# A fused two-block kernel: the feed-forward's entry norm, its factor moved behind the gate products

## The chip, the cores and the metric

The program runs on one core of a Trainium2 chip. The metric is the device time of one execution in microseconds (us). The kernel before took 909.75, 910.03 and 911.93 us in three runs, a median of 910.03 us. One more execution was recorded by the hardware profiler: 909.35 us, of which the page shows a span of 907.6 us from the first to the last instruction.

## What is computed

A residual stream x of 256 tokens by 1024 numbers passes three layers, each a mixer and a feed-forward. The change lies at the last feed-forward:

```
x = x + rms_norm_2(mix, attn_post_norm[l])
h = rms_norm_2(x, ffn_pre_norm[l])
f = (jax.nn.silu(h @ w_gate[l]) * (h @ w_up[l])) @ w_down[l]
x = x + rms_norm_2(f, ffn_post_norm[l])
```

rms_norm divides every token's row by the root of its mean square (plus 1e-6) and multiplies with a row of gains. silu(z) is z * sigmoid(z), which the kernel forms as 0.5 * z * (1 + tanh(z / 2)). All values are f32; w_gate and w_up are 1024 x 2816, w_down is 2816 x 1024.

## The kernel before

Tokens are two tiles of 128. A product in f32 is made of three in a rounded form: every weight piece (128 x 2048 numbers, 1 MB) is loaded into `raw`, rounded to `w_hi` by POOL or ACT, and its remainder `w_lo` is formed by DVE (L812 for a whole piece, L826 for halves, both an operation on two SBUF tensors); TensorE (PE) multiplies high by high, high by low and low by high. Every engine runs its instructions in the order in which the program writes them and waits on named semaphores. There is no planner; the order is written by hand.

Between a mixer's output product and the next feed-forward stands a *boundary*, numbered s = 1 to 5. At it PE finishes tile 0, then tile 1 in two halves of 512 columns; ACT sums squares (L1600); POOL turns the sums into factors (L647 adds, L648 takes the power -0.5); DVE multiplies with gains (L857), adds to x (L905) and forms the normed rows (L915); PE turns those (L2087) so that ACT and DVE can write them as `act_hl`; and the first feed-forward block runs by tile in `wide_by_tile`: 32 matmuls for tile 0, the turns of tile 1, 32 matmuls for tile 1, then 32 of the low parts of both.

There are two forms. Boundaries 2, 4 and 5 use `boundary`: for each tile first the post-norm's factor, then x, then the squares of x, then the pre-norm's factor, then the normed rows. Boundaries 1 and 3 use `boundary_later`: the pre-norm's own factor is left out of the rows and made up for behind the squared relu of those layers, so that no row waits for the sum of squares of the new x; there tile 1 is written as the sum of two terms (one by the output with both gains, one by the old x, L882 and L893), x itself is updated after that (L898), its squares come last, and POOL's `next_eps` (L655 to L658) turns them into the number that the next norm needs. In these boundaries tile 1's rows are turned in halves within the work on tile 0 (`halves_between`).

The feed-forward here has 11 blocks of 256 hidden columns. For a block PE computes gate and up into four banks, DVE adds their two parts (L1528, gate first, then up), ACT takes tanh of half the gate sum (L2060), DVE forms (1 + tanh) * gate and times up (L1532, L1533), ACT and DVE write high and low of the result (L2064, L1537), and PE multiplies it with w_down after the next block's gate and up.

Ahead of boundary 5 stands an attention. Its last steps on POOL scale eight tiles (`od`, L778); on DVE each head pair's row maxima, reciprocals and weights (L1414 to L1439) are followed by turns on PE.

Of the kernel before, what the change touches and what calls it, by code (L numbers as in the profile page):

```python
# [34 lines left out]
ALU = mybir.AluOpType  # L35
# [147 lines left out]
def two_blocks(nc, a, out):  # L183

    with ExitStack() as ctx:
# [111 lines left out]
        ssx = st[:, 160:164]  # L297
        rs_post, rs_pre = st[:, 150:152], st[:, 152:154]
        eps_next = st[:, 168:170]
        SCALE_LATER = (1, 3)  # L300
        junk = AR(0, M, D)
        gain_rows = AR(2048, P, p=KD)
        post_1, pre_1 = AR(4608, D), AR(7176, D)
        both_gains = (gain[0][:, :], AR(8200, D))
        gain_col = st[:, 176:176 + KD]
        eps4 = st[:, 184:188]
        first_row = AR(5432, M, P)
# [147 lines left out]
        with nc.Block() as block:  # L455
# [146 lines left out]
            def _(gp):  # L602
# [64 lines left out]
                def boundary(s, last):  # L667

                    hi_until(last + 1)
                    eps = [eps_next[:, m:m + 1] if s - 1 in SCALE_LATER else EPS for m in range(M)]  # L670
                    row_rsqrt(rs_post, ssh, 0, eps[0])
                    if s in SCALE_LATER:
                        row_rsqrt(rs_post, ssh, 1, eps[1])
                        next_eps(0)
                        next_eps(1)
                        cursor[0] = last + 5
                        gp.wait_ge(S("w_hi"), cursor[0])
                        return
                    all_normed = 4 * s + (2 if s >= 3 else 0)
                    row_rsqrt(rs_pre, ssx, 0)  # L680
                    gp.wait_ge(S("normed"), all_normed - 2)
                    if s == 4:
                        cursor[0] = last + 3
                        gp.wait_ge(S("w_hi"), cursor[0])
                        hi_until(last + 3)
                        row_rsqrt(rs_post, ssh, 1, eps[1])
                        row_rsqrt(rs_pre, ssx, 1)
                    else:
                        hi_until(last + 2)
                        row_rsqrt(rs_post, ssh, 1, eps[1])  # L690
                        row_rsqrt(rs_pre, ssx, 1)
                        cursor[0] = min(last + 4, FIRST["ffn"] + 2) + 1
                        gp.wait_ge(S("w_hi"), cursor[0])
# [83 lines left out]
                for i in range(8):  # L777
                    ins = gp.tensor_scalar(od[:, i, :], od[:, i, :], rs8[:, i:i + 1], None, ALU.mult)  # L778
                ins.then_inc(S("o_normed"), 1)
                cursor[0] = FIRST["w_out_2"] + 4  # L780
                gp.wait_ge(S("w_hi"), cursor[0])
                f0 = FIRST["ffn"]
# [11 lines left out]
                                         ALU.mult, ALU.add).then_inc(S("w_hi"), 1)  # L794
                cursor[0] = f0 + 3 * (FF_BLOCKS - 1)
                hi_until(N_PIECES)
                row_rsqrt(rs_post, ssh, 0)
                row_rsqrt(rs_post, ssh, 1)


            @block.vector
            def _(dve):
# [713 lines left out]
                pair_low_2(2)  # L1516
                lo_until(n + 19)
                pair_low_2(3)
                boundary(5, FIRST["ffn"] - 1)


                f0 = FIRST["ffn"]
# [1 line left out]
                def silu_gate(i):  # L1524
                    for j in range(2):
                        dve.wait_ge(S("ff_half"), 2 * i + j + 1)
                        dst = (gsum, usum)[j]
                        tt(dst, ps[:, UP + 2 * j:UP + 2 * j + 2, 0:T], htmp[:, 2 * j:2 * j + 2, :], ALU.add)\  # L1528
                            .then_inc(S("ff_sum"), 1)
                    dve.wait_ge(S("ff_tanh"), i + 1)  # L1530

                    link(stt(gsum, esum, 1.0, gsum, ALU.add, ALU.mult))  # L1532
                    tt(hb[:, 0:2, :], gsum, usum, ALU.mult).then_inc(S("ff_hidden"), 1)  # L1533
# [4 lines left out]
                        .then_inc(S("ff_lo"), 1)  # L1538

                lo_until(f0 + 2)  # L1540
                silu_gate(0)
                lo_until(f0 + 3)
                ff_lo(0)
# [21 lines left out]
            def _(act):  # L1565
# [68 lines left out]
                def boundary_later(s, last):  # L1634
                    post_square(0, 0, last)
                    post_square(0, 1, last)
                    post_square(1, 0, last)
                    hi(last + 2)
                    high_tile(0, TURN_BANK[s])
                    post_square(1, 1, last)  # L1640
                    x_squares(s, 0)
                    high_tile(1, TURN_BANK[s])
                    hi(last + 3)
                    hi(last + 4)
                    x_squares(s, 1)
                    act.wait_ge(S("ssq"), squares[0])

# [393 lines left out]
                pair_out(DH + 2, "att_out", 6, 6)  # L2041
                hi(n + 19)
                pair_out(DH + 3, "att_out", 7, 7)
                boundary(5, FIRST["ffn"] - 1)
                f0 = FIRST["ffn"]

                def gate_half(i, turn):
                    for j in range(2):
                        if j == 0:
                            act.wait_ge(S("front_out"), 2 * MLP_BLOCKS + i + 1)  # L2050
                        else:
                            piece_done(f0 + 1 if turn is None else f0 + 3, 0 if turn is None else turn, 3)
                        if turn is not None:
                            act.wait_ge(S("ff_sum"), 2 * i - 1 + j)
                        f(htmp[:, 2 * j:2 * j + 2, :], ps[:, UP + 2 * j:UP + 2 * j + 2, T:2 * T], ACT.Copy)\  # L2055
                            .then_inc(S("ff_half"), 1)
                    act.wait_ge(S("ff_sum"), 2 * i + 1)
                    if turn is not None:
                        act.wait_ge(S("ff_hidden"), i)
                    f(esum, gsum, ACT.Tanh, scale=0.5).then_inc(S("ff_tanh"), 1)  # L2060

                def ff_hi(i, dst=hl2):
                    act.wait_ge(S("ff_hidden"), i + 1)
# [17 lines left out]
            def _(pe):  # L2081
# [118 lines left out]
                def by_tile(v, m):  # L2200
                    return v.rearrange("p (a t) -> p a t", a=2)[:, :, m * P:(m + 1) * P]

                def wide_by_tile(n, turn_bank, out=False, halves_between=False):

                    def low_part(piece_, toks, cs):

# [5 lines left out]
                        return ins  # L2212

                    for m in range(M):
                        if m == 1 and halves_between:
                            turn_half(turn_bank, 1, 1)
                        elif m == 1:
                            turn_m(turn_bank, 1)
                            keep_warm(turn_bank, 4)
                        for h in range(2):  # L2220
                            pe.wait_ge(S("w_hi"), n + h + 1)
                            wh = pv_hl(w_hi, n + h)
                            for kk in range(4):
                                if halves_between and (m, h, kk) == (0, 1, 2):
                                    turn_half(turn_bank, 1, 0)
                                tile_lows(m, 4 * h + kk)
                                for c in range(4):
                                    ins = mm(by_tile(ps[:, UP + c, :], m), wh[:, kk, c * P:(c + 1) * P],
                                             by_tile(act_hl[:, 4 * h + kk, :], m), m == 0 and h == 0 and kk == 0, False)
                    arrived(n)  # L2230
                    arrived(n + 1)
                    for c in range(4):
# [190 lines left out]

                def mlp(n0, s):
                    blocks = MLP_BLOCKS * s
                    wide_by_tile(n0, ACC, out=True, halves_between=True)
                    lows[0] += TILE_LOWS


# [435 lines left out]
                        wide(n + h, UP, 4 * h, act_hl, h == 0, h == 1, 4, 512, i, per,  # L2865
                             read=free if h == 0 else None, out=h == 1)

                wide_by_tile(f0, ACC, out=True)
                gate_up(f0 + 2, 0, 0)
                pe.wait_ge(S("ff_lo"), 1)  # L2870
                tall(f0 + 4, ACC, hl2, 0, True, False, 2, 1024)
                with pe.Fori(1, FF_BLOCKS - 2) as i:
# [37 lines left out]
```

## Time and profile before

| | us |
|---|---|
| median of three runs | 910.03 |
| the profiled execution, own time | 909.35 |
| its span | 907.6 |
| TensorE busy in the span | 890.9 (98%) |
| DVE busy | 688.7 (76%) |
| POOL busy | 289.4 (32%) |
| ACT busy | 284.5 (31%) |

The page gives busy time by engine, the share of the chain that ended last by engine (TensorE 89% of the span, DVE 5%), and the granted clock of TensorE, which is full in all forty slices. The timeline lists instructions by start and length; what stands in brackets is the time that the engine idled before and who released it. A row with a count (x32) holds that many instructions in a row.

### The profile page before, as it was taken

Reading aid. Unit: us, or ns where it says so; the run is one execution under the profiler, and the core shown is the slowest. Engines: PE = TensorE matmul, PEld = TensorE weight load, DVE = VectorE, ACT = ScalarE, POOL = GpSimd, SP = SyncE. Lnnn points to the kernel's source line nnn. Section 1 sums busy time; section 2 is a strip of 40 time slices with the busy share of each in tenths; the row PEclk is TensorE's granted clock in tenths of the full one; section 3 lists DMA queues with packets and bytes.
Section 4 is the critical chain, followed back from the end, with each engine's and each line's share of the span. In section 5 each row is a group of like instructions: output and inputs, shape, how many; then the busy total and the mean of one; then the engine's idle time right before and its main releaser. Section 6 shows DMA issues by size and latency. Waiting matters only on the chain.

```text
span 907.6 us, 12926 instructions
## 1 busy us (share of the span) xinstructions
PE 890.9 (98%) x4866; PEld 748.5 (82%) x4866; DVE 688.7 (76%) x719; ACT 284.5 (31%) x564; POOL 289.4 (32%) x195
## 2 busy tenths in 40 slices
PE   8999999999999999999999999999999899999997
PEld 7987798888887787798888888888867788888885
DVE  6889888777777876888777776778886687776774
ACT  3638271111112510363111111544794421111112
POOL 6410123444434431222444443120030253333331
PEclk9999999999999999999999999999999999999999
DMA  8860636555567355137555565376305066656541
GB/s 285 328 232 1 232 99 233 194 196 196 196 226 261 104 209 192 54 105 264 186 185 185 185 232 187 101 247 218 132 2 184 29 206 212 199 175 200 185 162 47
DMA packets 82408, 160.30 MB, mean 177 GB/s; under 512 B 5096, under 2 KB 40698, under 8 KB 82368
## 3 DMA queue, kind: packets, MB, share of 16 engines
q1 hardware_dynamic: 82208, 159.68, 51.7%
q8 instruction: 27, 0.44, 0.2%
q10 hardware_dynamic: 160, 0.07, 0.0%
q14 instruction: 13, 0.11, 0.0%
HBM read 158.68 MB, written 1.05 MB: 176 GB/s over the span
## 4 chain that ended last, share of the span: by engine, by line
PE 89%; DVE 5%; ACT 2%; DMA 2%; issue 1%; POOL 1%; DVEq 0%; POOLq 0%; SPq 0%; ACTq 0%
PE ps L2083 86%; PE ps L2087 3%; DMA raw<-in_odd_w_pw 2%; DVE w_lo L1010 1%; DVE w_lo L812 1%; ACT arena L1600 1%; DVE arena L1439 0%; POOL w_hi L611 0%; POOL st L648 0%; DVE x_res L905 0%; DVE act_hl L1020 0%; ACT arena L1773 0%; POOL st L647 0%; DVE st L1415 0%; DVE nrm L915 0%
## 5 line engine op out<-in xcount | busy, mean ns | idle before, releaser
L812 DVE TENSOR_TENSOR w_lo<-raw,w_hi 128x2048 fp32r<-128x2048 f32 (+2 forms) x138 | 316.0, 2312 | 35.7 <-POOL w_hi L793 21.8
L2083 PE MATMUL ps<-act_hl,w_hi 128*128 128x512 f32 (+1 forms) x1088 | 240.9, 367 | 1.1 <-DVE arena L1050 0.3
L2083 PEld LDWEIGHTS ps<-act_hl,w_hi 128*128 128x128 f32 x1088 | 182.4, 189 | 31.2 <-issue 1.1
L2083 PE MATMUL ps<-w_hi,hl 128*128 128x512 f32 (+2 forms) x680 | 186.6, 384 | 0.6 <-DVE w_lo L812 0.6
L2083 PE MATMUL ps<-w_hi,act_hl 128*128 128x512 f32 (+3 forms) x656 | 181.0, 381 | 0.8 <-DVE act_hl L844 0.4
L626 POOL TENSOR_SCALAR w_hi<-raw 128x2048 fp32r<-128x2048 f32 x48 | 120.0, 2501 | 148.2 <-PE ps L2083 134.1
L2083 PEld LDWEIGHTS ps<-w_hi,hl 128*128 128x128 f32 (+1 forms) x680 | 125.7, 189 | 24.1 <-issue 0.8
L2083 PEld LDWEIGHTS ps<-w_hi,act_hl 128*128 128x128 f32 x656 | 118.5, 188 | 25.5 <-issue 3.4
L2083 PEld LDWEIGHTS ps<-act_hl,w_lo 128*128 128x128 f32 x960 | 129.1, 191 | 8.9 <-DVE w_lo L1010 0.7
L2083 PE MATMUL ps<-act_hl,w_lo 128*128 128x256 f32 x960 | 132.4, 283 | 0.6 <-DVE w_lo L1010 0.6
L2083 PE MATMUL ps<-w_lo,hl 128*128 128x512 f32 (+1 forms) x356 | 108.3, 378 | 0.0
L2083 PE MATMUL ps<-w_lo,act_hl 128*128 128x512 f32 (+1 forms) x328 | 104.9, 378 | 0.0
L611 POOL TENSOR_SCALAR w_hi<-raw 128x2048 fp32r<-128x2048 f32 (+3 forms) x24 | 49.7, 2073 | 143.2 <-PE ps L2083 118.0
L1593 ACT ACTIVATE w_hi<-raw 128x2048 fp32r<-128x2048 f32 (+3 forms) x44 | 82.3, 1869 | 31.6 <-PE ps L2083 13.4
L793 POOL TENSOR_SCALAR w_hi<-raw 128x2048 fp32r<-128x2048 f32 x27 | 55.7, 2064 | 96.8 <-PE ps L2083 92.8
L2083 PEld LDWEIGHTS ps<-w_lo,hl 128*128 128x128 f32 (+1 forms) x356 | 65.3, 185 | 12.7
L1220 DVE TENSOR_TENSOR hl<-arena,hl 128x512 fp32r<-128x512 f32 x28 | 52.9, 1894 | 28.6 <-ACT hl L1825 28.6
L2083 PEld LDWEIGHTS ps<-w_lo,act_hl 128*128 128x128 f32 x328 | 59.7, 188 | 10.9
L1817 ACT ACTIVATE arena<-ps 128x512 f32<-128x512 f32 x32 | 19.2, 599 | 127.3 <-PE ps L2083 123.0
L1210 DVE TENSOR_TENSOR arena<-ps,arena 128x512 f32<-128x512 f32 x32 | 22.1, 691 | 43.4 <-ACT arena L1817 43.4
L1825 ACT ACTIVATE hl<-arena 128x512 fp32r<-128x512 f32 x28 | 17.8, 635 | 117.3 <-PE ps L2083 117.3
L2055 ACT ACTIVATE arena<-ps 128x512 f32<-128x512 f32 x22 | 13.2, 599 | 99.3 <-PE ps L2083 99.3
(232 smaller groups left out, 789.4 us busy)
## 6 DMA issues: line engine op xcount, KB each, us to landing
raw<-in_mlp_w SPq DMA_DIRECT2D x64, 1024.0 KB, 5.3
raw<-in_w_gate SPq DMA_DIRECT2D x22, 512.0 KB, 4.0
raw<-in_w_up SPq DMA_DIRECT2D x22, 512.0 KB, 4.9
raw<-in_w_down SPq DMA_DIRECT2D x11, 1024.0 KB, 5.0
raw<-in_odd_w_pw SPq DMA_DIRECT2D x16, 512.0 KB, 6.1
raw<-in_w_in SPq DMA_DIRECT2D x8, 1024.0 KB, 7.0
raw<-in_even_w_in SPq DMA_DIRECT2D x4, 1024.0 KB, 9.3
raw<-in_even_w_out SPq DMA_DIRECT2D x4, 1024.0 KB, 7.4
```

What stands on the lines that cost most here:

```text
L611: gp.tensor_scalar(w_hi[slot_of(n)][:, 0:w], raw[slot_of(n)][:, 0:w], 1.0, 0.0, ALU.mult, ALU.add).then_inc(S("w_hi"), 1)
L626: gp.tensor_scalar(w_hi[slot_of(n)][:, :], raw[slot_of(n)][:, :], 1.0, 0.0, ALU.mult, ALU.add).then_inc(S("w_hi"), 1)
L793: gp.tensor_scalar(w_hi[slot_of(q)][:, :], raw[slot_of(q)][:, :], 1.0, 0.0, ALU.mult, ALU.add).then_inc(S("w_hi"), 1)
L812: tt(w_lo[slot_of(n)][:, 0:w], raw[slot_of(n)][:, 0:w], w_hi[slot_of(n)][:, 0:w].bitcast(F32), ALU.subtract).then_inc(S("w_split"), 1)
L1210: tt(htmp[:, c, :], ps[:, UP + 2 * j:UP + 2 * j + 2, 0:T], htmp[:, c, :], ALU.add)\
L1220: tt(dst[:, c, T:2 * T], hb[:, c, :], dst[:, c, 0:T].bitcast(F32), ALU.subtract)\
L1593: f(w_hi[slot_of(n)][:, 0:w], raw[slot_of(n)][:, 0:w], ACT.Copy).then_inc(S("w_hi"), 1)
L1817: f(htmp[:, 2 * j:2 * j + 2, :], ps[:, UP + 2 * j:UP + 2 * j + 2, T:2 * T], ACT.Copy)\
L1825: f(dst[:, 2 * j:2 * j + 2, 0:T], hb[:, 2 * j:2 * j + 2, :], ACT.Copy).then_inc(S("hid_hi"), 1)
L2055: f(htmp[:, 2 * j:2 * j + 2, :], ps[:, UP + 2 * j:UP + 2 * j + 2, T:2 * T], ACT.Copy)\
L2083: return pe.matmul(o, l, r, start=start, stop=stop, skip_group_check=True)
L2087: return pe.transpose(o, src, ident[0:src.shape[0], 0:src.shape[0]])
```

## The change

Boundary 5 becomes one of the later form, in three parts.

The rows: boundary 5 uses `boundary_later`. `both_gains` gets a third row (gains 9 and 10 multiplied, on POOL after the scaling of `od`), and all `wide_by_tile` now turn tile 1 in halves, so the four warming matmuls that stood behind the turns at boundary 5 go. Piece `FIRST["ffn"] + 1` is rounded by ACT instead of POOL.

The factor: after `next_eps` POOL takes the power of each tile's mean square (`ff_factor`). PE spreads the two columns over all partitions with two small matmuls, in `wide_by_tile` behind the high parts and ahead of the low parts, and waits there for `factor`. ACT copies the spread row to `factor_row`.

The gate: DVE multiplies the gate sum with `factor_row` into `esum`, and tanh is taken of that, in place. The gate and up sums that are multiplied stay without the factor, and the last norm gets `eps_next` in place of the constant.

```diff
-        SCALE_LATER = (1, 3)
+        SCALE_LATER = (1, 3, 5)
-        post_1, pre_1 = AR(4608, D), AR(7176, D)
-        both_gains = (gain[0][:, :], AR(8200, D))
+        post_1, pre_1 = AR(4608, D), AR(7168, D)
+        both_gains = (gain[0][:, :], AR(8200, D), AR(8192, D))
+        ff_factor, factor_row = st[:, 188:190], AR(3584, T)
...
                     if s in SCALE_LATER:
                         row_rsqrt(rs_post, ssh, 1, eps[1])
-                        next_eps(0)
-                        next_eps(1)
-                        cursor[0] = last + 5
+                        for m in range(M):
+                            next_eps(m)
+                            if s == 5:
+                                gp.tensor_tensor(ff_factor[:, m:m + 1], ssx[:, 2 * m:2 * m + 1], mhalf[:, 0:1], ALU.pow)\
+                                    .then_inc(S("factor"), 1)
+                        cursor[0] = last + (4 if s == 5 else 5)
...
                 ins.then_inc(S("o_normed"), 1)
+                gains_product(2, 9)
...
-                row_rsqrt(rs_post, ssh, 0)
-                row_rsqrt(rs_post, ssh, 1)
+                for m in range(M):
+                    row_rsqrt(rs_post, ssh, m, eps_next[:, m:m + 1])
...
-                boundary(5, FIRST["ffn"] - 1)
+                boundary_later(5, FIRST["ffn"] - 1)
...
                             .then_inc(S("ff_sum"), 1)
+                        if j == 0:
+                            dve.wait_ge(S("ff_sum"), 2 * i + 1)
+                            tt(esum, gsum, factor_row.unsqueeze(1).to_broadcast([P, 2, T]), ALU.mult)\
+                                .then_inc(S("ff_arg"), 1)
...
                 lo_until(f0 + 2)
+                dve.wait_ge(S("factor_row"), 1)
                 silu_gate(0)
...
-                    hi(last + 4)
+                    if s < 5:
+                        hi(last + 4)
                     x_squares(s, 1)
...
                 f0 = FIRST["ffn"]
+                act.wait_ge(S("spread"), 1)
+                f(factor_row, ps[:, ACC, 0:T], ACT.Copy).then_inc(S("factor_row"), 1)
...
-                    act.wait_ge(S("ff_sum"), 2 * i + 1)
-                    if turn is not None:
-                        act.wait_ge(S("ff_hidden"), i)
-                    f(esum, gsum, ACT.Tanh, scale=0.5).then_inc(S("ff_tanh"), 1)
+                    act.wait_ge(S("ff_arg"), i + 1)
+                    f(esum, esum, ACT.Tanh, scale=0.5).then_inc(S("ff_tanh"), 1)
...
+                def spread_factor():
+
+                    for m in range(M):
+                        pe.wait_ge(S("factor"), m + 1)
+                        ins = mm(ps[:, ACC, m * P:(m + 1) * P], ff_factor[:, m:m + 1].to_broadcast([P, P]), ident, True, True)
+                    ins.then_inc(S("spread"), 1)
...
-                        if m == 1 and halves_between:
+                        if m == 1:
                             turn_half(turn_bank, 1, 1)
-                        elif m == 1:
-                            turn_m(turn_bank, 1)
-                            keep_warm(turn_bank, 4)
...
+                    if factor_behind:
+                        spread_factor()
                     arrived(n)
...
-                wide_by_tile(f0, ACC, out=True)
+                wide_by_tile(f0, ACC, out=True, factor_behind=True)
                 gate_up(f0 + 2, 0, 0)
+                pe.wait_ge(S("factor_row"), 1)
                 pe.wait_ge(S("ff_lo"), 1)
```

TensorE at the feed-forward's entry, before (`nrm` are the rows to be turned, `act_hl` the block's input, `mask_neg` the warming matmuls):

```order
L2083 MATMUL ps<-act_hl,w_hi 128x2x128 x32
L2087 MATMUL ps<-cst,nrm 128x128 x8
L2083 MATMUL ps<-mask_neg,mask_id 128x512 x4
L2083 MATMUL ps<-act_hl,w_hi 128x2x128 x32
L2083 MATMUL ps<-act_hl,w_lo 128x256 x32
```

And now, with the two spreading matmuls (`st` holds the factors):

```order
L2094 MATMUL ps<-act_hl,w_hi 128x2x128 x24
L2098 MATMUL ps<-cst,nrm 128x128 x4
L2094 MATMUL ps<-act_hl,w_hi 128x2x128 x8
L2098 MATMUL ps<-cst,nrm 128x128 x4
L2094 MATMUL ps<-act_hl,w_hi 128x2x128 x32
L2094 MATMUL ps<-cst,st 128x128 x2
L2094 MATMUL ps<-act_hl,w_lo 128x256 x32
```

The turns moved into tile 0's work, the warming matmuls are gone, and the only new instructions stand ahead of the 32 low parts.

POOL from the scaling of `od` to the feed-forward's loop, now (L665 is the product of gains, L612 a piece's rounding, L678 the power that gives `factor`; before, L665, L656 to L659 and L678 were not here, and a second rounding and its wait stood in the middle):

```order
L782 TENSOR_SCALAR arena<-arena,st 128x128 x7
L665 TENSOR_TENSOR arena<-gain 128x1024 [waits gain2,gain1]
L612 TENSOR_SCALAR w_hi<-raw 128x2048 [waits pe_piece,landed0,w_hi]
...
L649 TENSOR_TENSOR st<-st 128x1 [waits pool_step]
L656 TENSOR_SCALAR st<-st 128x1 [waits ssq]
L657 TENSOR_TENSOR st<-st 128x1 [waits pool_step]
L658 TENSOR_TENSOR st<-st 128x1 [waits pool_step]
L659 TENSOR_SCALAR st<-st 128x1 [waits pool_step]
L678 TENSOR_TENSOR st<-st 128x1 [waits pool_step]
L789 UNCONDITIONAL_BRANCH [waits w_hi]
```

For each tile the factor's power comes fifth, behind the four steps of `next_eps`.

## Rows read from the trace of the kernel before

**Rows 1.** The page, part 1: busy us, share of the span and instructions
```profile
PE 890.9 (98%) x4866; PEld 748.5 (82%) x4866; DVE 688.7 (76%) x719; ACT 284.5 (31%) x564; POOL 289.4 (32%) x195
```

**Rows 2.** The waits of TensorE: who was waited for, us in total, times, longest
```profile
PE ps L2087 <- DVE nrm L915: 3.2, 3, 2.3
```

**Rows 3.** Timeline of TensorE at boundary 5: start us, length us, engine, line, operation
```profile
718.88 1.32 PE L2087 MATMUL ps<-cst,nrm 128*128 128x128 f32 x8 [2.33 <-DVE nrm L915]
720.04 1.03 PE L2083 MATMUL ps<-mask_neg,mask_id 128*128 128x512 bf16 x4
...
728.78 2.00 PE L2083 MATMUL ps<-act_hl,w_hi 128*128 128x512 f32 x8
...
740.79 0.70 PE L2083 MATMUL ps<-w_hi,hl 128*128 128x512 f32 x2 [0.60 <-DVE w_lo L812]
```

**Rows 4.** Timeline of DVE: the first gain product at boundaries 3 and 5
```profile
385.37 1.41 DVE L857 TENSOR_TENSOR nrm<-ps,gain 128x512 f32<-128x512 f32 x2 [0.95 <-PE ps L2083]
...
703.40 1.41 DVE L857 TENSOR_TENSOR nrm<-ps,gain 128x512 f32<-128x512 f32 x2 [4.60 <-PE ps L2083]
```

**Rows 5.** Timeline of TensorE at boundary 3, low parts and next block
```profile
403.11 4.00 PE L2083 MATMUL ps<-act_hl,w_lo 128*128 128x256 f32 x32
406.95 2.00 PE L2083 MATMUL ps<-act_hl,w_hi 128*128 128x512 f32 x8
```

**Rows 6.** Timeline of DVE and POOL at the end of boundary 3
```profile
401.97 1.41 DVE L898 SCALAR_TENSOR_TENSOR x_res<-arena,st,x_res 128x512 f32<-128x512 f32 x2
403.29 2.29 DVE L812 TENSOR_TENSOR w_lo<-raw,w_hi 128x2048 fp32r<-128x2048 f32 x1
...
404.95 0.79 POOL L655 TENSOR_SCALAR st<-st 128x1 f32<-128x1 f32 x1 [6.49 <-ACT arena L1600]
...
406.38 0.27 POOL L658 TENSOR_SCALAR st<-st 128x1 f32<-128x1 f32 x1
```

**Rows 7.** Timeline of DVE and POOL at boundary 5: new x, then its factor
```profile
714.61 1.42 DVE L905 SCALAR_TENSOR_TENSOR x_res<-nrm,st,x_res 128x512 f32<-128x512 f32 x2 [0.42 <-POOL st L648]
...
716.88 0.45 POOL L647 TENSOR_SCALAR st<-st 128x1 f32<-128x1 f32 x1 [2.38 <-ACT arena L1600]
717.41 0.56 POOL L648 TENSOR_TENSOR st<-st 128x1 f32<-128x1 f32 x1
```

**Rows 8.** Timeline of TensorE, early: four matmuls of the spreading kind
```profile
33.39 0.61 PE L2083 MATMUL ps<-cst,st 128*128 128x128 f32 x4
```

**Rows 9.** Timelines of POOL, DVE and TensorE in the attention; first, an earlier gains product
```profile
376.42 2.40 POOL L664 TENSOR_TENSOR arena<-gain 128x1024 f32<-128x1024 f32 x1 [9.49 <-DVE arena L1314]
...
666.31 0.85 POOL L765 TENSOR_TENSOR bc<-nrm,bc 128x120 f32<-128x120 f32 x2 [1.03 <-ACT nrm L2018]
672.87 4.93 POOL L778 TENSOR_SCALAR arena<-arena,st 128x128 f32<-128x128 f32 x8
...
666.78 0.40 DVE L1435 TENSOR_TENSOR st<-st,gates 128x4 f32<-128x4 f32 x1
...
679.22 0.16 DVE L1435 TENSOR_TENSOR st<-st,gates 128x4 f32<-128x4 f32 x1
...
680.48 0.87 PE L2087 MATMUL ps<-cst,arena 128*128 128x128 f32 x6 [0.60 <-DVE arena L1439]
```

**Rows 10.** Timelines of DVE and TensorE, third block of the feed-forward
```profile
758.90 1.37 DVE L1532 SCALAR_TENSOR_TENSOR arena<-arena 128x512 f32<-128x512 f32 x1
...
763.88 1.86 DVE L1537 SCALAR_TENSOR_TENSOR hl<-arena,hl 128x512 fp32r<-128x512 f32 x1 [0.67 <-ACT hl L2064]
...
774.08 0.63 PE L2083 MATMUL ps<-w_hi,hl 128*128 128x512 f32 x2
```

**Rows 11.** Timeline of TensorE: the first matmuls of all, and the last
```profile
1.14 3.86 PE L2083 MATMUL ps<-mask_neg,mask_id 128*128 128x512 bf16 x10 [1.14 <-POOL mask_neg L638]
...
901.41 0.39 PE L2083 MATMUL ps<-w_hi,act_hl 128*128 128x512 f32 x1
```

**Rows 12.** Windows after that: width, busy us by engine, granted clock, DMA
```profile
905.40:905.60 0.20, 0.00 (x0) 0.00 (x0) 0.00 (x0) 0.00 (x0) 0.00 (x0) 0.50 0.91 348
```

More of the change, by code:

```diff
@@ L2043, in _ @@
                 pair_out(DH + 3, "att_out", 7, 7)
-                boundary(5, FIRST["ffn"] - 1)
+                boundary_later(5, FIRST["ffn"] - 1)
                 f0 = FIRST["ffn"]
+                act.wait_ge(S("spread"), 1)
+                f(factor_row, ps[:, ACC, 0:T], ACT.Copy).then_inc(S("factor_row"), 1)
                 def gate_half(i, turn):
@@ L2201, in by_tile, with wide_by_tile @@
                     return v.rearrange("p (a t) -> p a t", a=2)[:, :, m * P:(m + 1) * P]
-                def wide_by_tile(n, turn_bank, out=False, halves_between=False):
+                def spread_factor():
[3 more added lines that the diff above has]
+                    ins.then_inc(S("spread"), 1)
+                def wide_by_tile(n, turn_bank, out=False, factor_behind=False):
                     def low_part(piece_, toks, cs):
@@ L2223, in wide_by_tile @@
                             for kk in range(4):
-                                if halves_between and (m, h, kk) == (0, 1, 2):
+                                if (m, h, kk) == (0, 1, 2):
                                     turn_half(turn_bank, 1, 0)
@@ L2425, in mlp @@
                     blocks = MLP_BLOCKS * s
-                    wide_by_tile(n0, ACC, out=True, halves_between=True)
+                    wide_by_tile(n0, ACC, out=True)
                     lows[0] += TILE_LOWS
```

## The prediction

> **What bounds the kernel now.** I read the busy line first: TensorE works 98% of the span [rows 1], so time can only come from what TensorE waits for, or from work taken off it. The waits of TensorE come next: the largest entry is 3.2 us for the normed rows (L915), of which one wait is 2.3 us [rows 2]. The timeline puts that one at boundary 5, the feed-forward's entry: TensorE has done tile 0's 32 matmuls and sits idle for 2.33 us until tile 1's rows are normed; then come the turns, four warming matmuls of 1.03 us in all, tile 1's 32 matmuls and the low parts, and block 2 starts at 728.78 [rows 3]. A last short wait of 0.60 us follows at the first down product (740.79, same rows). Then I looked for a stretch of this kernel that already does what the change will do: boundary 3 has the later form with the same 32 + 32 + 32 matmuls, so its rows serve as the model.
>
> **The entry, step by step.** I count from the first gain product on DVE, which starts when TensorE finishes tile 0 of the mixer's output, to the first matmul of block 2. Before: 728.78 - 703.40 = 25.38 us [rows 3, 4]. Boundary 3: 406.95 - 385.37 = 21.58 us [rows 4, 5]. The later form by itself is thus worth 3.80 us: the wait of 2.33, the warming matmuls of about 1.0, and some 0.5 of turns that no longer trail DVE.
>
> Now the added wait. The spreading matmuls stand between high and low parts. In boundary 3's clock the low parts start at 403.11 [rows 5], so that is when TensorE reaches the wait for `factor`. Tile 0's factor is there; tile 1's comes last in a long chain, and nothing behind the wait on TensorE can pass it: all 32 low parts are queued there. The chain: DVE makes the new x of tile 1 from 401.97 and goes straight on to the remainder of a weight piece, which ends at 403.29 + 2.29 = 405.58; POOL's first step starts at 404.95, takes 0.79 and ends at 405.74, just behind DVE's operation; the four steps end at 406.38 + 0.27 = 406.65 [rows 6]. At boundary 5 ACT rounds one piece less ahead of the squares, so they come earlier: POOL started 716.88 - 714.61 = 2.27 us after DVE began the new x [rows 7], here 401.97 + 2.27 = 404.24. But then DVE is in the middle of that remainder. POOL's short first step was stretched until DVE's ended in the model, so I let it end at the same 405.74. Behind the four steps the power takes 0.56 with a gap of 0.08 [rows 7]: 406.65 + 0.64 = 407.29. With 0.05 for TensorE to notice and about 0.1 for the second spreading matmul (four take 0.61 [rows 8]) the low parts start at 407.45 instead of 403.11: a wait of 4.34 us. Entry in all: 21.58 + 4.34 - 25.38 = **+0.54 us**.
>
> Bounds of this term. If POOL is not held by DVE, its first step takes 0.27 like the last one, the rest of the four 406.65 - 405.74 = 0.91, the power 0.64: 404.24 + 1.82 = 406.06, a wait of 3.10 and a term of -0.70. If one more step is held for another 0.5 (0.79 against 0.27 [rows 6]), it is +1.0. I take +0.54, since boundary 3 shows the same DVE operation at the same place.
>
> **The gains product in the attention.** POOL multiplies two rows of gains of 1024, behind the scaling of `od`, which ends at 672.87 + 4.93 = 677.80. The same operation took 2.40 us earlier [rows 9], so it holds POOL until about 680.27. POOL itself is free there. But DVE is then on the path: an operation of DVE on two SBUF tensors (L1435) normally takes 0.16, and took 0.40 while POOL multiplied two tensors: it started at 666.78 and ended at 667.18, POOL's at 667.16 [rows 9]. The L1435 of 679.22 falls into the new product and would end at about 680.30 instead of 679.38. Its weights feed the turns at 680.48, for which TensorE already waits 0.60 [rows 9], and those have no cover: **+0.92 us**. From there TensorE runs without a wait to the boundary, so nothing gives it back. Bounds: 0 if DVE isn't held, 2.40 if the whole product ends up on the path.
>
> **The gate's product, x11.** DVE gets one more operation of 128 x 512 per block, on SBUF alone: 0.69 free, up to 1.4 beside POOL (L1532 took 1.37 [rows 10]). It stands between gate sum and up sum, where DVE waits for ACT in most blocks anyway. What it could delay, the low half of a block's result (L1537), ends at 763.88 + 1.86 = 765.74, and the product that needs it starts at 774.08 [rows 10]: a cover of 8.3 us hides even the doubled cost, so I cost it at 0. Without cover it would be 0.7 to 1.4 us for each of ten blocks. The first block has least cover, since the wait of 0.60 at 740.79 ends a chain that starts at its sums; the new product there falls between the two halves of TensorE's low parts, while DVE waits, so the 0.60 stays (bounds: 0 to -0.6 and +0.7).
>
> **The rest.** `pre_1` on DVE (128 x 1024) runs ahead of the boundary, where DVE idled 4.60 us until tile 0 was done [rows 4]. ACT's rounding of a piece takes POOL's place as at boundary 3. The copy to `factor_row` runs while TensorE is in the low parts. SP's queue is passed by nothing; remainders come earlier relative to block 2, so pieces do too. The last norm's factor only takes another operand. All 0.
>
> **Sum.** 0.54 + 0.92 = +1.46 us on the profiled execution: 909.35 + 1.46 = 910.8. The median of the runs, 910.03, lies 0.68 above the profiled one, so I predict 910.03 + 1.46 = **911.5 us**. A change of under 0.3%, 2.7 us, I count as none that can be told.
>
> **Rivals.**
>
> The clock falls in the new wait (slower). The wait leaves TensorE idle for about 4.0 us, from the first spreading matmul to the second. The longest idle stretch at boundary 5 so far was 2.33, and the clock stayed. But after the last matmul of all (901.41 + 0.39 = 901.80) the clock is at half by 905.40 [rows 11, 12], 3.6 us later: a wait just above that length could drop TensorE to 1.2 GHz, and the low parts behind it would start there. The price from rows: the ten first matmuls of the program took 3.86, while four of the same warming kind took 1.03, which makes 2.6 for ten [rows 3, 11], so coming up again costs about 1.3; if all 32 low parts ran at half, 4.0 more [rows 5]. With the sum: 910.03 + 1.46 + 1.4 = 912.9, at worst 915.5. It decides from the point where the wait exceeds some 3.6 us. Against it: 3.6 is one observation, and with POOL not held the wait is 3.10 and the rival is dead. The Trainium skill speaks for it: "TensorE: Matmul & The Clock Gate", section "What's actually happening", says that "the default state is throttled, and activity releases the throttle". The trace agrees as far as the fall behind the last matmul goes.
>
> The chain is quick and the product free. POOL gets through between DVE's operations, and the L1435 isn't held: -0.70, with the first block's wait gone -1.3. That gives 910.03 - 0.7 = 909.3, at best 908.7. For it: 0.27 is the free length of a short POOL step. Against it: 0.79 at the same place in boundary 3.
>
> The wait is hidden after all and the change gives its whole 3.80: 906.2. That would need tile 1's squares done before TensorE ends tile 1's high parts. Against it: x of tile 1 is only begun at 401.97 in boundary 3, 1.1 us ahead of that point, and six more steps follow.
>
> DVE becomes the bound in the feed-forward: 0.7 or more per block, 917 or more. The cover of 8.3 us speaks against it.
>
> **Chances.** The forecast 0.62, the clock 0.22, quick chain 0.11, hidden wait 0.02, DVE bound 0.03. The clock's case lies around the line of +2.7 us, so I count two thirds of it as slower; of the forecast's own spread (entry to +1.0, product to +2.4) some 0.05 does as well: slower 0.15 + 0.05 + 0.03 = 0.23. Faster is the hidden wait and a scrap of noise: 0.03. Same: 0.74. The range: at the low end the quick chain, 909.2; at the high end the clock's case with some of the low parts at half speed, 914.0.
>
> **What would show it.** In the profile after: the matmul on `nrm` at boundary 5 has no idle time before it; the second spreading matmul (`ps<-cst,st`) has about 4 us, put down to POOL's power; from the first gain product to block 2 about 25.9 us; POOL's first step of `next_eps` for tile 1 ends right behind a DVE remainder. In the attention the turns at 680.5 come about 0.9 later with a wait of 1.5. In the feed-forward no new waits, and the 0.60 still there. The granted clock in the slices behind the wait tells the first rival from the forecast. I am wrong if the wait for the factor is under 3 or over 5 us, if L1435 isn't stretched, or if TensorE waits in any later block.

## The result and the profile after

The changed kernel takes 912.67 us (median of ten runs, 912.04 to 913.97) against 910.22 for the kernel before (ten runs on the same chip, 909.00 to 911.93). The ratio is 1.0025, with a 95% interval of 1.0018 to 1.0033. That is 2.45 us, inside the 0.3% that I count as no change, though the interval leaves out 1: by these runs the change is slower, by 0.18 to 0.33%. The profiled execution took 912.25 us with a span of 910.5, at a mean granted clock of 0.996 (the clock that TensorE was granted, as a share of full speed, averaged over the span); before's was at 0.999. All ten runs of after lie between 0.995 and 0.997.

The busy line first, from the page of after:

```profile
PE 892.1 (98%) x4866; PEld 750.5 (82%) x4866; DVE 699.5 (77%) x733; ACT 286.6 (31%) x566; POOL 297.5 (33%) x201
```

DVE has 10.8 us more work and the span is only 2.9 longer [rows 1]: the added products lie beside other work, as they were costed. The waits of TensorE in after:

```profile
PE ps L2094 <- POOL st L678: 3.8, 1, 3.8
PE ps L2098 <- DVE arena L1444: 2.6, 4, 1.3
...
PE ps L2098 <- DVE nrm L920: 0.9, 2, 0.6
```

The 2.3 us for the normed rows has gone [rows 2] (0.9 is left of the 3.2, at other places), and a wait of 3.8 for POOL's power (L678) has come. The second entry grew from 1.8: it holds the attention's turns. Now TensorE's timeline at boundary 5 of after:

```profile
721.76 0.38 PE L2094 MATMUL ps<-cst,st 128*128 128x128 f32 x2
725.98 0.76 PE L2094 MATMUL ps<-cst,st 128*128 128x128 f32 x2 [3.84 <-POOL st L678]
726.39 5.43 PE L2094 MATMUL ps<-act_hl,w_lo 128*128 128x256 f32 x32
731.66 2.00 PE L2094 MATMUL ps<-act_hl,w_hi 128*128 128x512 f32 x8
...
743.65 0.70 PE L2094 MATMUL ps<-w_hi,hl 128*128 128x512 f32 x2 [0.60 <-DVE w_lo L817]
```

The turns of tile 1's rows wait no more, and the second spreading matmul stands for 3.84 us (the trace lists each of the two spreading matmuls as two, x2). Behind it everything is slow: 5.27 us from the first low part to block 2, where the model at boundary 3 had 3.84 [rows 5], and 0.76 instead of 0.38 for a spreading pair. The windows of after (width, then busy time of PE, PEld, DVE, ACT and POOL, the granted clock, DMA) say why:

```profile
724.00:726.00 2.00, 0.02 (x1) 0.02 (x1) 0.23 (x1) 0.00 (x0) 1.58 (x5) 1.00 0.74 267
726.00:728.00 2.00, 2.00 (x9) 2.00 (x10) 0.00 (x0) 0.39 (x1) 0.00 (x0) 0.51 0.92 316
728.00:730.00 2.00, 2.00 (x14) 2.00 (x13) 0.00 (x0) 0.06 (x1) 0.00 (x0) 0.63 0.54 188
730.00:732.00 2.00, 2.00 (x18) 1.96 (x17) 1.32 (x2) 0.68 (x2) 0.00 (x0) 1.00 0.00 0
```

The clock stands at half (1.2 GHz) when the wait ends and comes back only during the low parts: 9 matmuls in two microseconds, then 14, then 18 (the last two of these are block 2's). The chain that TensorE waited for, on DVE and POOL of after:

```profile
704.00 1.41 DVE L862 TENSOR_TENSOR nrm<-ps,gain 128x512 f32<-128x512 f32 x2 [3.79 <-PE ps L2094]
...
720.61 1.41 DVE L903 SCALAR_TENSOR_TENSOR x_res<-arena,st,x_res 128x512 f32<-128x512 f32 x2
721.94 2.29 DVE L817 TENSOR_TENSOR w_lo<-raw,w_hi 128x2048 fp32r<-128x2048 f32 x1
```

```profile
722.88 1.51 POOL L656 TENSOR_SCALAR st<-st 128x1 f32<-128x1 f32 x1 [5.14 <-ACT arena L1610]
...
725.03 0.27 POOL L659 TENSOR_SCALAR st<-st 128x1 f32<-128x1 f32 x1
725.38 0.55 POOL L678 TENSOR_TENSOR st<-st 128x1 f32<-128x1 f32 x1
```

POOL's first step starts at 722.88 and is done at 724.39, just behind the remainder on DVE (721.94 + 2.29 = 724.23): held, as at boundary 3 [rows 6]. The entry is now 731.66 - 704.00 = 27.66 us, 2.28 more than before; the first down product follows 11.99 behind block 2 instead of 12.01 [rows 3]. The other place is the attention, DVE, TensorE and POOL of after:

```profile
677.61 2.35 POOL L665 TENSOR_TENSOR arena<-gain 128x1024 f32<-128x1024 f32 x1
...
678.87 0.17 DVE L1429 RECIPROCAL st<-st 128x4 f32<-128x4 f32 x1
679.07 0.90 DVE L1440 TENSOR_TENSOR st<-st,gates 128x4 f32<-128x4 f32 x1
...
681.07 0.88 PE L2098 MATMUL ps<-cst,arena 128*128 128x128 f32 x6 [1.35 <-DVE arena L1444]
```

The small DVE product takes 0.90 instead of 0.16 and ends with POOL's, and TensorE's wait grows from 0.60 to 1.35 [rows 9]. So 0.74 here and 2.28 at the entry make the span 2.9 longer, to within 0.1.

### The profile page after: what moved, and what is told of

It is laid out like the page before. It is cut to its first block, busy times and chain, and to the rows that moved or that the text cites. A ratio compares the mean times of both kernels' runs of the same rounds, so it can differ in the third digit from the quotient of the medians.

```text
span 910.5 us, 12941 instructions
## 1 busy us (share of the span) xinstructions
PE 892.1 (98%) x4866; PEld 750.5 (82%) x4866; DVE 699.5 (77%) x733; ACT 286.6 (31%) x566; POOL 297.5 (33%) x201
## 4 chain that ended last, share of the span: by engine, by line
PE 89%; DVE 5%; ACT 2%; DMA 2%; issue 1%; POOL 1%; DVEq 0%; POOLq 0%; SPq 0%; ACTq 0%
PE ps L2094 86%; PE ps L2098 3%; DMA raw<-in_odd_w_pw 2%; ACT arena L1610 1%; DVE w_lo L817 1%; DVE w_lo L1015 0%; DVE arena L1444 0%; POOL w_hi L612 0%; ACT arena L1784 0%; DVE st L1420 0%; DVE w_lo L831 0%; POOL st L649 0%; DVE arena L1542 0%; DVE x_res L910 0%; DVE hl L1546 0%
## 5 line engine op out<-in xcount | busy, mean ns | idle before, releaser
L627 POOL TENSOR_SCALAR w_hi<-raw 128x2048 fp32r<-128x2048 f32 x48 | 120.0, 2501 | 147.9 <-PE ps L2094 130.5
L612 POOL TENSOR_SCALAR w_hi<-raw 128x2048 fp32r<-128x2048 f32 (+3 forms) x23 | 53.9, 2346 | 140.6 <-PE ps L2094 118.2
L1603 ACT ACTIVATE w_hi<-raw 128x2048 fp32r<-128x2048 f32 (+3 forms) x45 | 84.2, 1871 | 31.8 <-PE ps L2094 13.4
L798 POOL TENSOR_SCALAR w_hi<-raw 128x2048 fp32r<-128x2048 f32 x27 | 58.1, 2153 | 89.3 <-PE ps L2094 85.4
```

Of the source, the lines that this page charges most:

```text
L612: gp.tensor_scalar(w_hi[slot_of(n)][:, 0:w], raw[slot_of(n)][:, 0:w], 1.0, 0.0, ALU.mult, ALU.add).then_inc(S("w_hi"), 1)
L627: gp.tensor_scalar(w_hi[slot_of(n)][:, :], raw[slot_of(n)][:, :], 1.0, 0.0, ALU.mult, ALU.add).then_inc(S("w_hi"), 1)
L798: gp.tensor_scalar(w_hi[slot_of(q)][:, :], raw[slot_of(q)][:, :], 1.0, 0.0, ALU.mult, ALU.add).then_inc(S("w_hi"), 1)
L1603: f(w_hi[slot_of(n)][:, 0:w], raw[slot_of(n)][:, 0:w], ACT.Copy).then_inc(S("w_hi"), 1)
```

## The experiments

Three questions: is the part of the loss beyond the forecast the clock; what makes the factor late; and is the wait where the spreading matmuls stand, or in the chain?

**1. The clock kept up (x1).** Twelve warming matmuls between the two spreading matmuls:

```
 for m in range(M):
+    if m == 1:
+        keep_warm(ACC + 1, 12)
     pe.wait_ge(S("factor"), m + 1)
```

> The changed kernel with twelve warming matmuls of 128x512 in TensorE's queue between the two spreading matmuls, so that TensorE works for about 3 us of the 3.84 us in which it waits for tile 1's factor. Theory (the clock): the granted clock stays at full, the 32 low parts take 3.9 us instead of 5.27 and the second spreading matmul 0.1 instead of 0.4; the factor is as late as before. That is 1.7 us less: 911.0 us. Rival (the low parts are slow for another reason, such as the weights that DMA writes at 316 GB/s just then): the low parts still take 5.3 us and the time stays at 912.7.

Measured: 911.05 (910.84 to 912.02, 11 runs). The timeline of TensorE:

```profile
721.79 0.38 PE L2094 MATMUL ps<-cst,st 128*128 128x128 f32 x2
...
726.01 0.49 PE L2094 MATMUL ps<-cst,st 128*128 128x128 f32 x2 [1.25 <-POOL st L678]
726.25 4.07 PE L2094 MATMUL ps<-act_hl,w_lo 128*128 128x256 f32 x32
730.16 2.00 PE L2094 MATMUL ps<-act_hl,w_hi 128*128 128x512 f32 x8
```

and its window behind the wait:

```profile
726.00:728.00 2.00, 1.99 (x16) 1.99 (x17) 0.00 (x0) 0.38 (x1) 0.00 (x0) 1.00 0.96 306
```

The factor comes at the same time (726.01 against 725.98), yet block 2 starts 1.5 us earlier, with the clock at full and DMA nearly as busy as in after (306 against 316 GB/s), so the rival is out. The clock costs after 912.67 - 911.05 = 1.62 us by the medians (on two chips, where before had 910.22 and 910.66) and 912.25 - 910.89 = 1.36 by the profiled executions.

**2. The gains product moved (x2).** Out of the last heads' stretch, behind POOL's last rounding for the up projection:

```
  hi_until(last + 1)
+ if s == 5:
+     gains_product(2, 9)
...
  ins.then_inc(S("o_normed"), 1)
- gains_product(2, 9)
```

> The changed kernel with POOL's product of two gain rows moved from behind the scaling of od to behind the rounding of the feed-forward's first piece (about 697), where DVE has 3.8 us to spare. Theory (the product holds one DVE operation on the attention's path): that operation falls from 0.90 back to 0.16 us, TensorE's wait for the turns from 1.35 to 0.60, and the time by 0.74: 911.9. Rival (DVE's delay there is absorbed anyway): no change, 912.7; if the product collides with DVE's work at its new place for more than the spare time, slower by up to 1.

Measured: 913.14 (911.66 to 914.01, 6 runs). The total missed by 1.2 us, though the place itself did what was expected: the wait at the turns fell to 0.60 and the stretch from the turns before (674.56) to these (680.93) is 6.37 us instead of 7.12 (681.07 - 673.95). At its new place the product ran beside a remainder on DVE, which took 4.48 us instead of 2.28, but DVE still idled 1.88 us before the first gain product. Two other things in its profiled execution ate the gain. It came to the stretch 0.61 later: 0.15 of that stood at 91 us already, and 0.4 came where the chain waits for the DMA of one weight piece, 14.48 us instead of 14.07 (from 268 us on), which the edit doesn't touch. And the clock was worse off, in two windows and the low parts of x2:

```profile
724.00:726.00 2.00, 0.18 (x1) 0.18 (x2) 0.06 (x1) 0.00 (x0) 1.42 (x5) 0.50 0.74 244
...
730.00:732.00 2.00, 2.00 (x16) 2.00 (x15) 1.20 (x2) 0.60 (x1) 0.00 (x0) 0.80 0.00 0
```

```profile
725.82 0.80 PE L2095 MATMUL ps<-cst,st 128*128 128x128 f32 x2 [3.84 <-POOL st L680]
726.27 6.07 PE L2095 MATMUL ps<-act_hl,w_lo 128*128 128x256 f32 x32
```

After the same idle time of 3.84 us, the clock fell earlier than in after, and stayed down longer: 6.07 against 5.43. With this noise in the kernel, 0.74 us can't be read from its total. Experiment 6 repeats the move where the clock is steady.

**3. The remainder behind the factor (x3).** DVE waits for the factor's row before the remainder of the third block, so no DVE operation holds POOL:

```
- lo_until(f0 + 2)
  dve.wait_ge(S("factor_row"), 1)
+ lo_until(f0 + 2)
```

> The changed kernel with one swap on DVE: it waits for factor_row first and forms the remainder of the third gate-up piece after that, so that DVE is idle while POOL makes tile 1's factor. Theory (POOL's first step is held by that remainder, and the clock falls because the wait is long): the step takes 0.3 instead of 1.51, the factor comes 1.2 us earlier, TensorE's wait is about 2.7, too short for the clock to fall; 1.2 + 1.4 + 0.3 = 2.9 us less: 909.8. Rival (the step is long by itself, or the clock falls at any wait of this kind): 912.7 in the first case, 911.5 in the second.

POOL and TensorE of x3:

```profile
722.70 0.30 POOL L656 TENSOR_SCALAR st<-st 128x1 f32<-128x1 f32 x1 [5.12 <-ACT arena L1610]
...
723.98 0.55 POOL L678 TENSOR_TENSOR st<-st 128x1 f32<-128x1 f32 x1
```

```profile
724.58 0.49 PE L2094 MATMUL ps<-cst,st 128*128 128x128 f32 x2 [2.63 <-POOL st L678]
```

POOL's step takes 0.30 instead of 1.51, and the wait falls by the same 1.21. The profiled execution took 909.30, 2.95 under that of after, but the median is 910.93 (909.30 to 911.55, 11 runs). The eleven runs are two groups: four at a mean clock of 0.998 with 909.30 to 910.10, about the theory's 909.8, and seven at 0.996 or 0.997 with 910.79 to 911.55, about the rival's 911.5. So with a wait of 2.63 the clock falls in some executions only. That sent me back to the kernel before, whose wait is 2.33; experiment 8 is on it.

**4. One factor for both tiles (x4).** TensorE spreads tile 0's factor twice and waits for that alone; tile 1's gates are scaled with the wrong tokens' factors.

```
- pe.wait_ge(S("factor"), m + 1)
- ins = mm(ps[:, ACC, m * P:(m + 1) * P], ff_factor[:, m:m + 1].to_broadcast([P, P]), ident, True, True)
+ pe.wait_ge(S("factor"), 1)
+ ins = mm(ps[:, ACC, m * P:(m + 1) * P], ff_factor[:, 0:1].to_broadcast([P, P]), ident, True, True)
```

> The changed kernel with the factor of tile 0 spread over both tiles, so that tile 1's factor, still made, is waited for by nobody; tile 1's gate is therefore scaled by the wrong tokens' factors. Theory (the later form by itself is worth 3.8 us at the entry, and everything it gains is lost in the wait): no wait of TensorE at the spread, clock at full, block 2 starts 21.8 us after the first gain product instead of 27.66, the time is 5.9 us less: 906.8. Rival (the entry would be held by something else as soon as the factor is not, a remainder or the squares): 908.5 or more, with a new wait in front of the low parts or block 2.

Measured: 907.04 (906.73 to 907.54, 5 runs), ratio to before 0.9966 (0.9952 to 0.9980). TensorE:

```profile
721.78 0.60 PE L2094 MATMUL ps<-cst,st 128*128 128x128 f32 x4
722.14 4.08 PE L2094 MATMUL ps<-act_hl,w_lo 128*128 128x256 f32 x32
726.05 2.00 PE L2094 MATMUL ps<-act_hl,w_hi 128*128 128x512 f32 x8
...
738.04 0.70 PE L2094 MATMUL ps<-w_hi,hl 128*128 128x512 f32 x2 [0.61 <-DVE w_lo L817]
```

Without the wait the change gains: 912.67 - 907.04 = 5.63 us is what the wait costs, some 4.0 of standing (x1 less x4) and 1.6 of clock. The entry is 726.05 - 704.02 = 22.03 us, against an expected 21.8. Nothing behind the wait takes its place.

**5. The spread behind the low parts (x5).** The factor is only needed by the first gate product, so the spreading matmuls go behind all 32 low parts, ACT's copy behind the first gate half, and DVE's wait to the product:

```
- if factor_behind:
-     spread_factor()
  arrived(n)
  arrived(n + 1)
  for c in range(4):
...
+ if factor_behind:
+     spread_factor()
```

> The spreading matmuls stand behind all 32 low parts instead of ahead of them, and ACT copies the factor's row behind the first gate half; DVE waits for it only before the first gate product. Theory (TensorE's queue stands still because the spread is in front of work that needs no factor): the low parts start at once and fill the time in which POOL's factor is made, so the wait of 3.84 us shrinks to under 0.8 and the low parts take 3.84 at full clock instead of 5.27; block 2 starts about 5 us earlier: 912.25 - 5.0 = 907.2 in the profile. Rival (the wait only moves): the first gate product now waits for the row and for its turn beside POOL's roundings of 4.2 us, the first block's chain ends about 2.5 us later, and the 0.60 wait of TensorE at the end of the entry grows to about 3.1: 909.7.

Measured: 907.04 (906.82 to 907.65, 5 runs), ratio 0.9964 (0.9951 to 0.9978). TensorE of x5:

```profile
721.71 4.00 PE L2096 MATMUL ps<-act_hl,w_lo 128*128 128x256 f32 x32
725.55 0.86 PE L2096 MATMUL ps<-cst,st 128*128 128x128 f32 x4
726.17 2.10 PE L2096 MATMUL ps<-act_hl,w_hi 128*128 128x512 f32 x8
...
738.26 0.70 PE L2096 MATMUL ps<-w_hi,hl 128*128 128x512 f32 x2 [0.61 <-DVE w_lo L817]
```

POOL's chain is as slow as in after (first step 1.51, power from 725.32 to 725.87), and TensorE hardly notices: the spreading matmuls take 0.86 instead of 0.60. The result is the same as with no wait at all, and it is the whole computation. The rival, that the wait moves into the gate chain, is out: the 0.60 wait stays at 0.61.

**6. The chain shortened instead (x6), and the product moved too (x7).** x6 is x3 with tile 1's new x ahead of a half remainder on DVE, and POOL's power right behind the step it reads (the last lines stand in `next_eps`, the pair of lines above them ahead of and behind the new x):

```
- lo_half(last + 2, 1)
+ if s < 5:
+     lo_half(last + 2, 1)
...
+ if s == 5:
+     lo_half(last + 2, 1)
...
+ if factor:
+     gp.tensor_tensor(ff_factor[:, m:m + 1], h, mhalf[:, 0:1], ALU.pow).then_inc(S("factor"), 1)
```

> As x3 (the remainder of the third feed-forward block behind the factor's row), and tile 1's new x ahead of the second half remainder on DVE (1.22 us earlier), and POOL's power for the factor right behind the step it reads instead of behind four steps (about 0.9 earlier). Theory (the wait is exactly as long as the chain new x, sum of squares, factor): the factor comes about 2.1 us earlier than in x3, the wait falls from 2.63 to about 0.5, the clock stays at full: 909.3 - 2.1 = 907.2 in the profile. Rival (another link sets the end: ACT's rounding of 1.91 us ahead of the sums of squares, or POOL's step held again by a two-input step of DVE): the wait stays above 1.5 and the time at 908.2 or more.

> As x6, and the gains' product moved out of the last heads' stretch on POOL to behind the last rounding of the up projection, as in x2. Theory: with a steady clock the 0.74 us that the product cost in the last heads (a DVE step of 0.90 instead of 0.16) shows in the total: 0.7 less than x6, 906.5 in the profile. Rival (the product only moves its cost, since in x2 the total did not fall): the same time as x6, or above.

Measured: x6 908.46 (908.13 to 909.25, 11 runs), x7 907.81 (907.19 to 908.21, 7 runs). For x6 neither side is quite right: the wait went to 1.27, not to 0.5 and not above 1.5, and the time lies where the rival had it.

TensorE and POOL of x6:

```profile
723.53 0.49 PE L2096 MATMUL ps<-cst,st 128*128 128x128 f32 x2 [1.27 <-POOL st L660]
```

```profile
721.92 0.38 POOL L656 TENSOR_SCALAR st<-st 128x1 f32<-128x1 f32 x1 [4.06 <-ACT arena L1612]
...
722.92 0.56 POOL L660 TENSOR_TENSOR st<-st 128x1 f32<-128x1 f32 x1
```

Counted from the first gain product, the new x and POOL's first step came 1.1 us earlier than in x3, where I had reckoned 1.22. But the power reads the third of POOL's four steps, so it could pass only one: it starts 1.00 behind the first step (721.92 to 722.92) instead of 1.28, which is 0.28 gained and not 0.9. The rival's links hardly showed either: POOL's first step took 0.38 against 0.30 in x3, and it starts 2.32 behind the new x (2.27 in x3), so ACT's squares moved with the new x. But no run of x6 has a mean clock under 0.998. x7 is 0.65 below x6: with the clock steady, the product's cost shows in the total at about the 0.74 of the trace. Its 906.5 was missed all the same, because x6 itself came 1.1 above its number (908.29 against 907.2 in the profiled execution).

**7. Both ideas (x8, x9).** x8 is x7 with the spread between the first and second half of the low parts; x9 is x5 with the product moved.

> As x7, with the spreading matmuls between the first and the second 16 low parts, so that the last half microsecond of waiting lies under the first 16; DVE makes the third block's remainder when tile 1's factor is there, ahead of its wait for the row. Theory: TensorE waits nowhere in the entry, block 2 starts about 0.5 earlier than in x7, but the first gate sum now comes while DVE is in the remainder of 2.29 us, which gives 0.5 to 1.3 of it back at the 0.60 wait: 906.0 to 907.5, no better than x7. Rival (the first block's chain has slack enough): 906.0, clearly below x7.

> x5 and the moved gains' product together: the spreading matmuls behind all low parts, the product out of the last heads' stretch. Theory (the wait and the product are two separate losses, each taken back by itself): x5's 907.04 less the 0.65 by which x7 was below x6: 906.4. Rival (the gate chain, not TensorE, ends the entry of x5, so that an earlier arrival of TensorE there is worth nothing): 907.0.

Measured: x8 906.75 (906.13 to 907.35, 5 runs), x9 906.41 (906.18 to 906.65, 5 runs). x8 lies in the expected stretch but 1.06 below x7, where it was to be no better. There was more to gain than I had reckoned, since x7 still waited 1.28 and not 0.5: block 2 starts 1.26 earlier, counted from the first gain product. And the collision that I charged cost only 0.17 between block 2 and the first down product, whose wait stays at 0.61, as the rival has it. x9 met its number: the wait and the product are two separate losses. It beats both kernels, with a ratio to before of 0.9955 (0.9942 to 0.9969), some 4 us. About one of the four is clock that before itself loses in some runs (experiment 8): against before with its clock kept, x10, it is 909.36 - 906.41 = 2.95 us. TensorE of x9, where the entry is 725.52 - 703.29 = 22.23 us, and the turns in the attention:

```profile
680.36 0.88 PE L2101 MATMUL ps<-cst,arena 128*128 128x128 f32 x6 [0.60 <-DVE arena L1445]
...
721.05 4.00 PE L2097 MATMUL ps<-act_hl,w_lo 128*128 128x256 f32 x32
724.89 0.88 PE L2097 MATMUL ps<-cst,st 128*128 128x128 f32 x4
725.52 2.07 PE L2097 MATMUL ps<-act_hl,w_hi 128*128 128x512 f32 x8
```

**8. The kernel before, kept warm (x10).** Eight warming matmuls in its 2.33 us wait:

```
 elif m == 1:
+    keep_warm(turn_bank, 8)
     turn_m(turn_bank, 1)
```

> The kernel before, with eight warming matmuls in the 2.33 us wait of boundary 5 (about 1.9 us of them; nothing else changed). So far 48 runs of the kernel before fall into two groups by their mean granted clock: 18 at 0.999 with a median of 909.40, and 30 at 0.997 or 0.998 with one of about 910.9. Theory (before loses its clock too, in that wait, in some executions): with the wait filled all runs are of the first kind, 909.4 with none above 910.4 and every clock at 0.998 or more, about 1.0 less than the median of before. Rival (the two groups come from somewhere else): both groups stay, median 910.5.

Measured: 909.36 (908.89 to 909.91, 11 runs), every run at 0.998 or 0.999, ratio 0.9990 (0.9981 to 0.9999); fifteen runs of before beside it had 909.12 to 911.21. TensorE:

```profile
715.89 1.90 PE L2083 MATMUL ps<-mask_neg,mask_id 128*128 128x512 bf16 x8
718.38 1.32 PE L2087 MATMUL ps<-cst,nrm 128*128 128x128 f32 x8 [0.58 <-DVE nrm L915]
...
728.27 2.00 PE L2083 MATMUL ps<-act_hl,w_hi 128*128 128x512 f32 x8
```

The work takes no less time (728.27 - 702.89 = 25.38, the entry of before to the hundredth); the second group has gone. So the kernel before lost its clock in that wait too, in about 39 of the 63 runs that stand beside experiments 1 to 8 (0.997 or 0.998, median 910.83, against 909.37 for the 24 at 0.999). The border is not sharp: three of the 24 took 910.38 to 910.82, and x10 has 0.998 in two runs of 909.36 and 909.85. Part of the mean is the half clock behind the last matmul [rows 12], which costs nothing. The profiled execution that I read was one that kept its clock, and no trace of before shows the fall itself; that it happens in this wait is shown by x10, where filling the wait ended it.

## Why the prediction was right and where it was not

The range held (912.67 within 909.2 to 914.0), because its upper end was set for the clock's case. "No change that can be told" held by its line of 2.7 us, with luck: before loses its clock in part of its runs too, and against before with the clock kept (x10) the change is 912.67 - 909.36 = 3.31 us slower. The forecast of 911.5 was 1.2 us low: its mechanism came as told, and the clock's rival, given 22%, came on top of it. By the prediction's own steps:

- **The wait.** Predicted 4.34 us from the point where the low parts could start to their start. On that count it was 726.39 - 721.76 = 4.63 in after, 3.84 of it idle, and 726.25 - 721.79 = 4.46 in x1, where the clock is at full. Right, and for the reason given: x3 took the hold of DVE on POOL away and got 1.21 of it back. The lower bound (POOL not held, 3.10) was fair: on the same count x3 had 724.83 - 721.57 = 3.26. The first spreading matmul, about 0.2, stood in no term.
- **The entry.** Predicted 25.92, measured 27.66. In x1, with the clock kept up, it was 730.16 - 704.03 = 26.13. The model of boundary 3 and the wait are therefore right to 0.2; the other 1.5 are the clock.
- **The gains product.** Predicted +0.92, measured +0.74 at the place and 0.65 in the total (x6 to x7). The mechanism is as told: DVE's step ended with POOL's. POOL's product ended 0.3 sooner than I had it (679.96 against 680.27), DVE's step began only 0.15 sooner.
- **The gate's products, `pre_1` and the rest at 0.** Right: from the first down product on, the chain of waits has TensorE alone, without a break, for 153.87 us in after and 153.85 before. The row of each, after first:

```profile
743.65 153.87 PE ps L2094 x810
```

```profile
740.79 153.85 PE ps L2083 x810
```

- **The sum.** Predicted +1.46. With the clock kept in both kernels, x1 less x10 is 911.05 - 909.36 = +1.69 (on two chips).
- **The step that failed** is the clock's condition. I wrote that the clock "stayed" in the 2.33 us wait and set the point of decision at a wait of "some 3.6 us"; both came from one execution. The wait of 2.33 lost the clock in about 39 of 63 runs, one of 2.63 in 7 of 11, one of 3.84 in all ten. So there is no edge at 3.6, and 22% was too little. The rival's size was near: 1.4 predicted, 1.62 measured, 912.9 named and 912.67 found. In part that is luck: its price came from the ten first matmuls of the program, and the windows of before show a granted clock of 1.00 over them (0 to 5 us), so the rows don't show that those ten were slow by the clock. And the very fall that gave the 3.6, the one behind the last matmul, comes at 2.2 us in the trace of x3 and at 5.2 in that of x6, and in between in the other ten. The last matmul and the window in which the granted clock (third from the end) falls, x3 and then x6:

```profile
901.31 0.39 PE L2094 MATMUL ps<-w_hi,act_hl 128*128 128x512 f32 x1
903.80:904.00 0.20, 0.00 (x0) 0.00 (x0) 0.20 (x1) 0.00 (x0) 0.00 (x0) 0.81 0.00 0
```

```profile
900.30 0.39 PE L2096 MATMUL ps<-w_hi,act_hl 128*128 128x512 f32 x1
905.80:906.00 0.20, 0.00 (x0) 0.00 (x0) 0.00 (x0) 0.00 (x0) 0.00 (x0) 0.64 0.00 0
```

- **The base.** I put the 0.68 between the profiled execution and the median of three runs down as a plain offset. It was the same effect: the profiled run had kept its clock, and the median is a mix of two groups. That is why the difference of the medians (2.45) is smaller than 1.69 + 1.62 = 3.31: before pays part of the clock's price as well.

The passage cited from the Trainium skill ("TensorE: Matmul & The Clock Gate", section "What's actually happening") goes on to say that the point where the throttle is released differs between runs, because the watching runs on freely and doesn't begin with the kernel. It says so of the rise, not of the fall. The runs show such a spread for the fall, by the two groups of one and the same kernel, but none shows that this is its reason. The sentence could have warned me of a chance instead of an edge, and I had not used it.

## What to carry to other kernels

Where a wait is moved onto TensorE, look at what is queued behind it that doesn't need the value: putting the two spreading matmuls behind 32 independent ones was worth as much as taking the wait away (x5 and x4 both 907.04), and more than shortening the chain (x6, 908.46). An idle stretch of TensorE like the ones here (2.3 us and more) has two prices, its length and a chance of half clock behind it: before trusting a profile, see whether the runs' times form groups by their mean clock. A cost of 0.7 us is to be tested in a version whose clock is steady (x7 against x6), not in one where it isn't (x2).

## What I had not expected of the hardware

- The clock's fall isn't tied to one length of idle time: in two idle stretches of 3.84 us it was at full from 724 to 726 in one execution (after) and at half in the other (x2), and the low parts took 5.43 and 6.07. In x2 it had fallen by 724.0, 2.0 us behind the first spreading matmul; in after it fell near 726.1, after 3.9. With idle stretches of 1.3 us and less (x1, x6, x7) no trace shows a fall.
- A POOL step on 128x1 took 1.51 us while DVE was in an operation on two SBUF tensors of 128x2048, and 0.30 without it (x3). The other way round, a DVE product on 128x4 took 0.90 beside a POOL product of 1024 columns instead of 0.16, while a reciprocal on 128x4 directly ahead of it, in the same POOL product, kept its 0.17.
